# Where the turns and the half chunks stand at the start of five stages of a two-layer transformer block

**Profile.** One profiled execution on the slowest core, in us unless ns is written; L12 is line 12 of the kernel. 1 busy time (PEld: TensorE's weight loads), 2 busy tenths in 40 slices (PEclk: granted clock), 3 DMA queues, 4 the chain that ended last, 5 costly groups with the idle time before them and its releaser, 6 DMA issues.

```text
span 2551.7 us, 31714 instructions
## 1 busy us (share of the span) xinstructions
PE 2487.0 (97%) x13463; PEld 2052.5 (80%) x13463; DVE 1431.0 (56%) x1555; ACT 1093.6 (43%) x1216; POOL 149.7 (6%) x171
## 2 busy tenths in 40 slices
PE   8999999999999999999998999999999999999998
PEld 6888778778888888888877977877888888888876
DVE  5556775665445545455556667656545444545564
ACT  5445432454434334334435445554434434334442
POOL 4000324000000000000000000000000000000100
PEclk9999999999999999999999999999999999999999
DMA  7556511556555555565553654356555555555543
GB/s 256 195 177 212 173 31 69 198 170 230 182 197 181 196 188 184 192 196 182 181 181 115 207 164 153 113 168 228 188 188 192 183 196 186 194 189 189 184 168 127
DMA packets 224851, 453.22 MB, mean 178 GB/s; under 512 B 7866, under 2 KB 16376, under 8 KB 223436
## 3 DMA queue, kind: packets, MB, share of 16 engines
q1 hardware_dynamic: 219165, 430.63, 51.1%
q0 software_dynamic: 3648, 17.54, 2.1%
q10 hardware_dynamic: 1902, 3.07, 0.4%
HBM read 445.52 MB, written 2.10 MB: 175 GB/s over the span
## 4 chain that ended last, share of the span: by engine, by line
PE 92%; DVE 4%; ACT 2%; DMA 1%; issue 1%; DVEq 0%; SPq 0%; ACTq 0%
PE psum L295 28%; PE psum L297 28%; PE psum L296 27%; PE psum L780 1%; PE psum L895 1%; DMA raw<-in_w_mlp_up 1%; DVE wlo L284 1%; PE psum L1718 1%; PE psum L1709 1%; DVE uTl L437 1%; PE psum L1035 0%; PE psum L415 0%; PE psum L1036 0%; PE psum L1037 0%; ACT uTh L435 0%
## 5 line engine op out<-in xcount | busy, mean ns | idle before, releaser
L284 DVE TENSOR_TENSOR wlo<-raw,whi 128x2048 fp32r<-128x2048 f32 (+1 forms) x408 | 938.1, 2305 | 731.9 <-ACT whi L279 731.2
L279 ACT ACTIVATE whi<-raw 128x2048 fp32r<-128x2048 f32 (+1 forms) x408 | 774.0, 1902 | 768.8 <-DMA raw<-in_w_mlp_down 329.8
L295 PE MATMUL psum<-whi,uTh 128*128 128x512 f32 (+2 forms) x2176 | 856.3, 394 | 20.3 <-DVE uTl L437 12.3
L297 PE MATMUL psum<-whi,uTl 128*128 128x512 f32 (+2 forms) x2176 | 843.8, 388 | 0.0
L296 PE MATMUL psum<-wlo,uTh 128*128 128x512 f32 (+2 forms) x2176 | 843.3, 388 | 0.0
L295 PEld LDWEIGHTS psum<-whi,uTh 128*128 128x128 f32 x2176 | 410.5, 189 | 110.6 <-issue 26.0
L297 PEld LDWEIGHTS psum<-whi,uTl 128*128 128x128 f32 x2176 | 410.3, 189 | 82.1
L296 PEld LDWEIGHTS psum<-wlo,uTh 128*128 128x128 f32 x2176 | 410.7, 189 | 80.3 <-issue 2.4
L295 PE MATMUL psum<-whi,hTh 128*128 128x512 f32 x1024 | 400.1, 391 | 0.0
L297 PE MATMUL psum<-whi,hTl 128*128 128x512 f32 x1024 | 398.6, 389 | 0.0
L296 PE MATMUL psum<-wlo,hTh 128*128 128x512 f32 x1024 | 398.4, 389 | 0.0
(11 more groups left out here) (355 smaller groups left out, 1405.8 us busy)
## 6 DMA issues: line engine op xcount, KB each, us to landing
raw<-in_w_mlp_up SPq DMA_DIRECT2D x128, 1024.0 KB, 5.5
raw<-in_w_mlp_down SPq DMA_DIRECT2D x128, 1024.0 KB, 5.0
raw<-in_ab_w_in SPq DMA_DIRECT2D x48, 1024.0 KB, 5.2
raw<-in_w_ple_gate SPq DMA_DIRECT2D x32, 1024.0 KB, 5.0
raw<-in_c_w_in SPq DMA_DIRECT2D x24, 1024.0 KB, 5.3
raw<-in_ab_w_out SPq DMA_DIRECT2D x16, 1024.0 KB, 5.2
raw<-in_c_w_out SPq DMA_DIRECT2D x16, 1024.0 KB, 5.1
raw<-in_c_w_in SPq DMA_DIRECT2D x12, 736.0 KB, 4.6
```

The lines of the kernel that those rows point to most:

```text
L279: act.activation(whi[:, q, :, 0:n], raw[:, q, :, 0:n], ACT.Copy).then_inc(hi_ready, 1)
L284: dve.tensor_tensor(wlo[:, q, :, 0:n], raw[:, q, :, 0:n], whi[:, q, :, 0:n].bitcast(F32), ALU.subtract).then_inc(lo_ready, 1)
L295: pe.matmul(o, xh, hi, start=(q == 0 and k == 0), stop=False)
L297: last = pe.matmul(o, xl, hi, start=False, stop=(q == 3 and k == 3))
```

**Timings so far.**

- time, median of 3 runs: 2553.45 us (2550.72 to 2554.88)
- span of the profiled execution: 2551.7 us
- TensorE matmuls busy: 2487.0 us (97%)
- VectorE busy: 1431.0 us (56%)
- ScalarE busy: 1093.6 us (43%)
- mean rate from and to memory: 178 GB/s
- chain of waits that ended last: 92% TensorE, 4% VectorE, 2% ScalarE, 1% DMA

**Reference program.**

```python
for i in range(DEPTH):                     # DEPTH = 2
    u = rms_norm(h, mix_pre_g[i])
    m = mixer_ab(u, ...) if i % 2 == 0 else mixer_c(u, ...)   # u @ w_in ... @ w_out
    h = h + rms_norm(m, mix_post_g[i])
    u = rms_norm(h, mlp_pre_g[i])
    h = h + rms_norm(jnp.square(jax.nn.relu(u @ w_up)) @ w_down, mlp_post_g[i])
    e = p[i] @ w_ple_proj[i]
    gate = jax.nn.sigmoid(h @ w_ple_gate[i])
    h = h + rms_norm(e * gate, ple_post_g[i])
```

**Change tried.** On TensorE, groups 2 and 3 (the second tile's first) are turned between the two halves of chunk 1 for the first tile, and groups 6 and 7 between the two halves of chunk 2; before, they stood ahead of chunk 0 for the second tile and ahead of the whole of chunk 2. On VectorE, the low part of chunk 1 comes before the low parts of groups 0 and 1 (it was behind them), the updates of groups 4 and 5 follow those of 2 and 3 directly (they stood behind the low parts of groups 2 and 3), and the low parts of groups 4 and 5 come behind the updates of groups 6 and 7 (they stood ahead of them). The instructions themselves are the same.

```diff
-    def mm_chunk(pe, q, par_, n, tiles, lhs):
-
-        for k in range(4):
+    def mm_chunk(pe, q, par_, n, tiles, lhs, blocks=range(4)):
+
+        for k in blocks:
...
-        def chunk(q, tiles, groups):
+        def chunk(q, tiles, groups, blocks=range(4)):
             pe.wait_ge(lo_ready, 4 * s + q + 1)
             pe.wait_ge(*mark("xT_lo", st, groups))
-            return mm_chunk(pe, q, par_, n, tiles, lhs)
+            return mm_chunk(pe, q, par_, n, tiles, lhs, blocks)
+        front, back = range(2), range(2, 4)
         G_pe(pe, st, 0)
         G_pe(pe, st, 1)
         pe.wait_ge(*free)
         chunk(0, (0,), 1)
-        chunk(1, (0,), 2)
+        chunk(1, (0,), 2, front)
         G_pe(pe, st, 2)
         G_pe(pe, st, 3)
+        chunk(1, (0,), 2, back)
         chunk(0, (1,), 3).then_inc(mm_used, 1)
         G_pe(pe, st, 4)
         G_pe(pe, st, 5)
         chunk(1, (1,), 4).then_inc(mm_used, 1)
+        chunk(2, range(TT), 6, front)
         G_pe(pe, st, 6)
         G_pe(pe, st, 7)
-        chunk(2, range(TT), 6).then_inc(mm_used, 1)
+        chunk(2, range(TT), 6, back).then_inc(mm_used, 1)
         chunk(3, range(TT), 8).then_inc(mm_used, 1)
...
         tail_dve(dve, prev, 1)
+        split_lo(dve, s, 1, n)
         for g in (0, 1):
             G_out(dve, st, g, gain, False)
-        split_lo(dve, s, 1, n)
         rstd_tile(dve, link, st, prev, 1)
-        for g in (2, 3):
+        for g in (2, 3, 4, 5):
             h_update(dve, st, *GROUPS[g])
         for g in (2, 3):
             G_out(dve, st, g, gain, False)
-        for g in (4, 5):
-            h_update(dve, st, *GROUPS[g])
         split_lo(dve, s, 2, n)
-        for g in (4, 5):
-            G_out(dve, st, g, gain, False)
         m_last(dve, prev, 1)
         for g in (6, 7):
             h_update(dve, st, *GROUPS[g])
+        for g in (4, 5):
+            G_out(dve, st, g, gain, False)
         split_lo(dve, s, 3, n)
         for g in (6, 7):
             G_out(dve, st, g, gain, False)
```

**Forecast.** TensorE, busy 97% of the span, was taken to bound the kernel. MLP stages 7.4 us, plus projection 1.0, less gate stages 0.8, gave 7.6 us: from 2553.45 to 2546 us, range 2541 to 2552.

**Effect.** The edit hardly moved the run time (-0.23%).

The changed kernel takes 2546.81 us (median of 10 runs, 2544.66 to 2550.05) against 2554.25 us before (10 runs): a ratio of 0.9977, 95% interval 0.9967 to 0.9986. The medians are 7.4 us apart; the ratio stands for 5.9 us, and its interval for 3.6 to 8.4 us. The execution whose profile is shown is the fastest of the ten.

What follows compares the result with a forecast made beforehand.

Steps and rivals of the forecast that it cites:

- The MLP stages: Starts of the two MLP stages: 4.6 us of waits and slow clock saved, new waits given back, net 3.7 us faster each.
- The clock in the MLP stages: Twelve matmuls behind the second tile's wait: with so short a gap the clock stays up, 1.56 us more gained.
- The gate stages: Starts of the gate stages: later first matmul, most of it given back by shorter turns, net 0.4 us slower each.
- The delay of the first matmul: Start of each gate stage: chunk 1's low part moves ahead, so the first matmul comes an estimated 1.8 us later.
- The danger named in the forecast: Gate stages and projection: longer first gaps drop the clock, costing 1.8 + 1.56 and 1.2 + 1.56 us; slower overall 0.06.
- The projection: Start of the attention projection: first matmul about 1.2 us later, outweighed by shorter waits afterwards, net 1.0 us faster.
- the end of the 1.59 us wait before the last groups: MLP stages: earlier updates of h, with half of chunk 2 standing ahead, remove the whole 1.59 us.
- The total: Whole kernel: 7.4 + 1.0 - 0.8 = 7.6 us faster, from 2553.45 to about 2546 us; faster given 0.62.

**Why the prediction's total held, and which of its terms did not.**

**The main cause.** The two new places where TensorE turns groups carry the gain: between the halves of chunk 1 (groups 2 and 3, the first turn below) and of chunk 2 (groups 6 and 7, the second turn). With TensorE's new order and VectorE's old one the kernel took 2545.57 us (ratio 0.9975, 0.9966 to 0.9984), as little as with the full change (0.9977, 0.9967 to 0.9986); VectorE's new order alone gave 0.9997 (0.9988 to 1.0006). With VectorE's old order, turning groups 2 and 3 between the halves of chunk 1 gave 0.9982 (0.9973 to 0.9991) by itself, and turning groups 6 and 7 between the halves of chunk 2 gave 0.9985 (0.9976 to 0.9994). With VectorE's new order the first turn decides: with it alone put back, the kernel took 2555.6 us, 1.0008 (0.9999 to 1.0018).

The second turn gains only with VectorE's old order. VectorE's new order alone took 2551.38 us (2548.12 to 2555.22), and with the second turn added to it the kernel took the 2555.6 us just named (2552.2 to 2559.86). In the profiled executions that addition makes the projection 3.5 us and each MLP stage 0.6 us longer: TensorE then waits ahead of chunks 2 and 3, for 1.52 and 1.08 us in the projection and 0.32 and 0.35 us in the MLP stages, where it did not wait without the turn. VectorE's new order has the low parts of groups 4 and 5, which chunk 2 needs, behind the updates of groups 6 and 7. The full change without its second turn was not run, so whether it would be faster still is open.

The table gives the change of each stage in the profiled executions against the kernel before, in us: how far the same TensorE instructions ahead of the stage and behind it moved, one less the other. The end is taken in the next slab, so that its waits count too. "Elsewhere" is all that the change does not touch. Each row is one execution; that of the full change is the fastest of ten (2544.66 us), and that with the first turn put back the slowest of ten (2559.86 us).

| kernel | mlp0 | ple0 | c_in | mlp1 | ple1 | elsewhere |
|---|---|---|---|---|---|---|
| full change | -4.57 | -0.18 | -0.42 | -4.34 | -0.20 | +0.94 |
| TensorE's order alone | -3.42 | -0.46 | -1.24 | -3.18 | -0.44 | -1.47 |
| VectorE's order alone | -2.46 | +2.59 | -2.70 | -0.69 | +2.75 | +1.37 |
| full, chunk 1's low part put back | -3.09 | -0.28 | -0.81 | -2.94 | -0.25 | -0.70 |
| full, first turn put back | -1.87 | +2.53 | +0.78 | -0.07 | +2.71 | +2.32 |
| first turn alone | -2.08 | +0.16 | -1.54 | -1.83 | +0.16 | +0.27 |
| second turn alone | -0.57 | -0.59 | +0.31 | -1.43 | -0.61 | -0.01 |

**The MLP stages: right in mechanism, a little too small.** The forecast was 3.7 us each; they gained 4.57 and 4.34 us. Of these, 3.77 and 3.67 us come in the stage's first slab, as forecast. The other 0.80 and 0.67 us come in the slab behind it, for which the forecast had no term: TensorE waited there for a low part of the weights before (0.47 and 0.33 us), and no longer does. In mlp0 the wait before the second tile's chunk went from 1.99 to 0.67 us (forecast 0.56), the wait for the last groups from 1.59 us to none, and the new waits are 0.60 us (forecast 0.7) and 0.35 us (forecast 0.2). All waits from the stage's start to the end of the next slab's first chunks sum to 6.41 us before and 4.02 us after. With 1.6 us from the clock that is 4.0 us. The rest is what a wait costs beside its idle time. The eight transposes of a pair of groups take 1.29 us when they must wait for an update between the two, and 1.03 us otherwise. And a matmul lasts 0.39 us, while the next starts 0.23 us after it in an unbroken run, so a break costs about 0.16 us of overlap: an estimate from these two rows.

**The clock in the MLP stages: right.** Behind the 2 us wait in an MLP stage twelve matmuls took 4.42 us, at a granted clock of 0.57 from 554 to 557 us, and 2.83 us after the change, at 1.00. Eight traces bear this out. In the four kernels that turn groups 2 and 3 behind the whole of chunk 1, the eight MLP stages have a wait of 1.97 to 2.05 us there, and a granted clock of 0.50 to 0.75 over the 3 us behind it, each time. In the four kernels with half a chunk between, the eight MLP stages have at most 0.99 and 0.67 us in one piece, and the clock is 1.00 over the 3 us behind the wait for the low parts each time. (In two of these eight it had fallen at the stage's first wait, and was up again by then.) The half chunk comes with the shorter wait in all of them, so which of the two keeps the clock up is not shown. The two levels are 1.2 and 2.4 GHz. The Trainium skill ("TensorE: Matmul & The Clock Gate", section "What's actually happening") says that the clock is gated to half until activity releases it. As to the half the trace agrees, with 0.43 us from one 512-column matmul to the next at the low level and 0.23 us at the high one. The Trainium skill ("TensorE: Matmul & The Clock Gate", section "Wait — 56ns, not 53.3ns?") gives 426.7 and 215.7 ns for this spacing. The first agrees with the trace, the second is a little below the measured one.

The clock does not explain all of the full change's gain, but more of the single turn's. One minus the granted clock, times the span, is the time that a low clock takes from an engine that is busy throughout. It averages 14.4 us before (33 runs) and 12.0 us after (10 runs): about 2.4 us, of a gain of 7.4 us. With TensorE's order alone it is 10.4 us, so about 4.0 of 7.7 us. With the first turn alone it is 9.3 us against 15.3 us of the kernel before beside it (21 runs): 6.0 us, enough for the whole 4.0 us that it gained. With VectorE's order alone it is 16.7 us, 2.3 us more than before: its low clock can have eaten what its shorter waits gained. Each average is good to about 1 us.

**The gate stages: the sign was wrong.** The forecast was 0.4 us slower each; they got 0.18 and 0.20 us faster. The delay of the first matmul was right (1.73 us measured in ple0, 1.8 us forecast). What came back was too small in the sum: the 0.95 and 0.19 us of later waits went entirely, and the transposes fell from 1.15 to 1.04 us and from 1.29 to 1.04 us. Against the 1.73 us these alone would leave the stage about 0.2 us slower; two waits fewer, at about 0.16 us each beside their idle time, make up most of the rest, by estimate. The danger named in the forecast, that the longer first wait drops the clock there, did not show in this execution: the granted clock was 1.00 behind both 2.80 us waits. In four other gate stages with the same wait (VectorE's order alone, and the full change with the first turn put back) it was 0.50 to 0.67, and those stages lost 2.5 to 2.8 us. One execution of the full change was profiled, so that the clock stays up there in every run is not shown.

**The projection: the failed step.** The forecast said that shorter waits would outweigh a first matmul 1.2 us late (1.16 us measured), for 1.0 us net. The waits did not get shorter in sum: 2.10 + 0.30 + 0.37 + 1.82 + 2.33 = 6.92 us before, 3.26 + 1.03 + 1.52 + 1.09 + 0.21 = 7.11 us after. The second turn is what fails here: the 2.33 us wait before the last groups became waits of 1.52 us before chunk 2 and 1.09 us before chunk 3. By itself, with VectorE's old order, it turns the 2.33 us into 1.07, 1.08 and 0.20 us, and the stage loses 0.31 us. That chunks of 368 columns are too short to cover VectorE's work fits (with 512 columns the same two waits are 0.60 and 0.35 us), but no run varies it. The 0.42 us gained come from the transposes, 0.69 us less. The clock fell in this stage both before (0.51 from 1394 to 1397 us) and after, then behind the longer first wait (0.50 from 1373 to 1376 us), the danger that the forecast named. TensorE's order alone gained 1.24 us here, and VectorE's order alone, without a turn and without any wait at the last groups, 2.70 us.

**VectorE's order: credited with more than it brings.** The forecast put the end of the 1.59 us wait before the last groups down to updates that come earlier and to the half chunk together. Either does it alone: the wait is gone with TensorE's order alone and with VectorE's order alone. In the MLP stages VectorE's order adds 1.2 us (in mlp1, where the clock stays up in both: 4.34 against 3.18 us gained), since chunk 1's low part then fills the idle 1.9 us before the first group is split and group 2's update no longer comes 0.98 us late. On top of TensorE's order it gives that back in ple0, c_in and ple1 (0.28, 0.82 and 0.24 us). Whether it is worth anything in total these runs cannot tell: 0.9977 against 0.9975, with intervals that overlap.

**The total** of 7.6 us came out near the 7.4 us measured because these errors have both signs; that they cancel so closely is luck. In the profiled pair the five stages gained 9.7 us, and 1.6 us were lost in c_out, which is unchanged: the clock fell there after the change (0.62 from 1614 to 1618 us) and not before.

**What to carry to other kernels.**

Where one engine must wait for a hand-over that takes a few microseconds on two others, issue the producing instructions half a block early and put the rest of the block over the hand-over. It costs no work. With VectorE's old order the two turns' gains added up (4.0 and 3.1 us); with its new order the second turn cost 4.2 us instead. So an order on one engine has to be tried against each order on the other. Ask of each reordering on the helper engine what it does at every stage that shares the code: the same move filled an idle 1.9 us in two stages and delayed the first matmul in three.

**What the runs showed that was not expected.**

- Behind about 1 us of transposes and a wait of 2 us in front of the second tile's chunk, the clock fell in eight of eight MLP stages. With six matmuls between the two, and so a shorter wait, it was up in eight of eight.
- The wait before the first matmul of an MLP stage, 2.19 to 2.40 us, let the clock fall in only five of sixteen stages (granted clock 0.50 to 0.75 over the 3 us behind it).
- A longer wait does not always do it: the 2.80 us before the first matmul of a gate stage were followed by a granted clock of 0.50 to 0.67 in four stages (VectorE's order alone, and the first turn put back), and of 1.00 in both gate stages of the full change. What tells the ones from the others stays open.
- The clock thus moves time between stages that nobody touched: 1.62 us in c_out between the two profiled executions.
